# Attention of a hybrid decoder step: sample keys loaded in four strips and turned by VectorE, half of the weight products on GpSimd

## The chip, the cores and the metric

The kernel runs on one NeuronCore of a Trainium2 chip. The engines are named as the profile names them: PE (TensorE, matmuls and transposes into PSUM), PEld (its weight loads), DVE (VectorE), ACT (ScalarE), POOL (GpSimd) and SP (SyncE, which here only issues DMAs). The DMAs of SP go into one queue (q1), those of POOL into another (q0), and both run on the core's 16 DMA engines. Time is device microseconds of one execution, from launch to the last output; lower is better.

## The reference, cut to what matters

One layer of a decoder: a combined projection, attention beside a recurrent branch, an output projection, then routed experts. The change lies in the attention. It is stick-breaking attention, for 2048 prompt positions and for 8 sample sequences of 4 new tokens that each read 4096 cached keys and values through a page table:

```python
PAST_LEN = 4096; PAGE_SIZE = 128; HEAD_DIM = 64; N_HEADS_A = 8; SEQ = 2048; DEC_BATCH = 8; DEC_SEQ = 4
def stick_breaking_block(q, k, v, bias, q_pos, k_pos):
    z = jnp.einsum('bqhd,bkhd->bhqk', q, k) * (HEAD_DIM ** -0.5) + bias[None, :, None, None]
    causal = k_pos[None, :] < q_pos[:, None]
    log_1m_beta = jnp.where(causal, jax.nn.log_sigmoid(-z), 0.0)
    tail = lax.cumsum(log_1m_beta, axis=3, reverse=True) - log_1m_beta
    w = jnp.where(causal, jnp.exp(jax.nn.log_sigmoid(z) + tail), 0.0)
    return jnp.einsum('bhqk,bkhd->bqhd', w, v)
```

All values are float32. One page holds 128 cached positions of 8 heads by 64, so it is 128 rows of 2 KB, 256 KB. The 8 sequences read 256 pages of keys and 256 of values. The kernel computes the products of (1 - sigmoid) by a scan with multiplication from the last key to the first.

## The kernel before

The program runs phase after phase: modulation, prompt projection, sample projection, attention, router and experts, final norm. Attention starts near 697 us and ends near 1511 us of the profiled execution. Within it every engine follows an order written out by hand; a loop over `n`, the tick, places the work, and semaphores tie the engines together.

**Prompt items.** There are 320 items, one for each pair of heads, tile of 128 queries, chunk of up to 512 keys and parity of the head; one is started per tick. For item n, PE makes scores into `zb` (L1291); ACT makes two sigmoids of them, `leave` (L1135) and `take` (L1137); DVE scans `leave` into `left` (L1253, `TENSOR_TENSOR_SCAN`), with the start value put into `left` by a memset or a copy of one column (L1150, L1152); one tick later DVE multiplies `take` by `left`, the weights (L1159); PE transposes the weights in four blocks into a bank of `tb` (L1304); ACT copies them to `wT`, and DVE does so for every fourth item (L1067, L1168); PE multiplies them with the values (L1326). Four buffers each of `take`, `leave` and `left` let four items be under way.

**Sample units.** The sample's work is spread over the same ticks in 16 units of 19 ticks; position p within a unit says what stands where. A unit serves 4 sequences with 4 pages each, so 16 pages of keys. In the kernel before, SP loads key pages in groups of 4 into two slots `kp` (L953, L954; the trace calls the memory `w_out`, since `kp` and the value slots `vp` lie in it): a page is one DMA of 128 rows of 2 KB, one row per partition. PE transposes each group by 128x128 blocks into `tb`, 16 steps of 4 transposes per unit (L1339, at p = 0 to 15), ACT copies 13 of the 16 results to `kTs` (L1074), DVE the other three (L1175; `kTs` lies in `rowsP` and `rowsS`). At p = 17 PE makes the sample's scores from `kTs` (L1349); then sigmoids (L1087, L1088), a scan (L1200) and a product (L1203) follow, and one unit later PE transposes the weights (L1357) and multiplies them with value pages at p = 4, 7, 10, 13 (L1366). POOL loads the value pages (L1056) and otherwise has little to do.

**What SP queues.** Between key pages SP also queues zero fills of two scratch tensors, 32 pieces of `xs_d` (L972, two DMAs of 64 rows of 2 KB) and `ys_d` (L973, one DMA of 816 KB, written as 102 rows by 4 copies of 2 KB), and at a few units queries, keys and values of the next pair of heads (L964, L965, L968). A slot is loaded again when PE has transposed what was in it.

PE, DVE, ACT and POOL each execute in program order. An instruction that waits holds back everything behind it on its engine.

## Time and profile before

| | |
|---|---|
| median of 3 runs | 2825.01 us (2823.09 to 2826.18) |
| profiled execution | 2821.11 us, of which the span of instructions is 2819.6 us |
| PE busy | 2586.6 us, 92% of the span |
| DVE busy | 1379.9 us, 49% |
| ACT busy | 1055.4 us, 37% |
| POOL busy | 648.4 us, 23% |
| DMA moved | 577.06 MB, mean 205 GB/s |

Such a page gives the busy time of each engine and its share of the span. The shares average over phases with different limits, so the attention's stretch has to be read by itself: by the table of stretches, by the groups of instructions inside it, by who waited for whom, and by the DMA queues inside it. DMA share is the mean busy share of the 16 DMA engines; a packet is one contiguous piece that one DMA engine moves. "SPq" rows are the DMA issues of SP: how long the queue's processor was held by each.

### The profile page before, as it was taken

Reading aid. Unit: us, or ns where it says so; the run is one execution under the profiler, and the core shown is the slowest. Engines: PE = TensorE matmul, PEld = TensorE weight load, DVE = VectorE, ACT = ScalarE, POOL = GpSimd, SP = SyncE. Lnnn points to the kernel's source line nnn. Section 1 sums busy time; section 2 is a strip of 40 time slices with the busy share of each in tenths; the row PEclk is TensorE's granted clock in tenths of the full one; section 3 lists DMA queues with packets and bytes.
Section 4 is the critical chain, followed back from the end, with each engine's and each line's share of the span. In section 5 each row is a group of like instructions: output and inputs, shape, how many; then the busy total and the mean of one; then the engine's idle time right before and its main releaser. Section 6 shows DMA issues by size and latency. Waiting matters only on the chain. (4 is left out here: it accounts for less than half of the span.)

```text
span 2819.6 us, 64656 instructions
## 1 busy us (share of the span) xinstructions
PE 2586.6 (92%) x23589; PEld 1361.0 (48%) x23589; DVE 1379.9 (49%) x2816; ACT 1055.4 (37%) x1938; POOL 648.4 (23%) x918
## 2 busy tenths in 40 slices
PE   6999999996799899899998999789999998899978
PEld 3444444442455445454543555445555554555533
DVE  2151423333678788687886777522222222222228
ACT  2221314121677777687773222122222221122214
POOL 0202020101021211111111222343333333333333
PEclk9999999998899999999999999899999999999989
DMA  9011111126586766767675344399999789999947
GB/s 335 15 61 44 45 45 43 62 85 244 174 271 218 264 234 224 262 213 244 225 262 187 116 140 139 143 261 295 281 301 299 210 257 306 323 309 297 305 134 315
DMA packets 297027, 577.06 MB, mean 205 GB/s; under 512 B 80278, under 2 KB 96727, under 8 KB 292812
## 3 DMA queue, kind: packets, MB, share of 16 engines
q1 hardware_dynamic: 194472, 427.99, 47.4%
q0 software_dynamic: 102016, 146.26, 16.9%
q8 instruction: 116, 1.90, 0.3%
q14 instruction: 99, 0.81, 0.1%
q10 hardware_dynamic: 324, 0.10, 0.0%
HBM read 461.12 MB, written 112.29 MB: 203 GB/s over the span
## 5 line engine op out<-in xcount | busy, mean ns | idle before, releaser
L1253 DVE TENSOR_TENSOR_SCAN left<-leave,left 128x512 f32<-128x512 f32 (+3 forms) x320 | 358.4, 1120 | 134.9 <-ACT leave L1135 134.1
L442 PE MATMUL bank<-xnT,w_in 128*128 128x512 f32 x768 | 330.3, 592 | 0.0
L2056 DVE TENSOR_TENSOR sg<-sg,bank 128x128 f32<-128x128 f32 x160 | 46.0, 288 | 562.5 <-ACT sg L1992 561.3
L2023 PE MATMUL bank<-w,hT 128*32 128x256 f32 x5120 | 297.5, 380 | 1.5 <-issue 1.1
L1056 POOL DMA_DIRECT2D w_out<-in_cache_v x256 | 137.6, 538 | 660.9 <-issue 658.6
L1935 POOL DMA_DIRECT2D rowsP<-xs_d x328 | 218.0, 665 | 200.0 <-DMA rowsP<-xs_d 111.4
L2016 PE MATMUL bank<-w,o_sq 128*32 128x256 f32 x3840 | 218.0, 384 | 30.2 <-DVE o_sq L2051 23.2
L442 PEld LDWEIGHTS bank<-xnT,w_in 128*128 128x128 f32 x768 | 145.6, 190 | 181.8 <-issue 178.9
L1992 ACT ACTIVATE sg<-bank 128x128 f32<-128x128 f32 x160 | 44.4, 278 | 501.2 <-PE bank L2016 501.2
L1619 PE MATMUL bank<-w_out,w 128*128 128x512 f32 x512 | 227.7, 597 | 1.8 <-DVE w L1683 1.8
L442 PE MATMUL bank<-w_in,xnT 128*128 128x512 f32 x512 | 220.4, 592 | 0.0
L2023 PEld LDWEIGHTS bank<-w,hT 128*32 128x32 f32 x5120 | 160.1, 110 | 124.2 <-DVE hT L2060 25.7
L2016 PE MATMUL bank<-oT,o_sq 128*32 128x256 f32 x3712 | 205.8, 379 | 7.1 <-DVE o_sq L2051 7.1
L1304 PE MATMUL tb<-ident,take 128*128 128x128 f32 x1088 | 181.7, 284 | 29.5 <-DVE take L1159 25.7
L1135 ACT ACTIVATE leave<-zb,nbiasP 128x512 f32<-128x512 f32 (+3 forms) x320 | 204.6, 639 | 8.0 <-PE zb L1297 8.0
L1137 ACT ACTIVATE take<-zb,biasP 128x512 f32<-128x512 f32 (+3 forms) x320 | 207.3, 648 | 0.0
L1159 DVE TENSOR_TENSOR take<-take,left 128x512 f32<-128x512 f32 (+3 forms) x320 | 194.6, 608 | 15.5 <-DVE left L1253 0.4
L1949 POOL DMA_DIRECT2D ys_d<-y x164 | 115.6, 709 | 365.3 <-DMA ys_d<-y 180.8
L1291 PE MATMUL zb<-w 64*128 64x512 f32 (+3 forms) x640 | 164.1, 590 | 31.0 <-ACT take L1137 19.9
L1304 PEld LDWEIGHTS tb<-ident,take 128*128 128x128 f32 x1088 | 119.8, 142 | 146.7 <-issue 77.4
L1339 PE MATMUL tb<-ident,w_out 128*128 128x128 f32 x1024 | 159.9, 280 | 25.3 <-DMA w_out<-in_cache_k 15.7
L2016 PEld LDWEIGHTS bank<-w,o_sq 128*32 128x32 f32 x3840 | 125.2, 111 | 118.2 <-DVE o_sq L2051 26.3
(408 smaller groups left out, 3402.1 us busy)
## 6 DMA issues: line engine op xcount, KB each, us to landing
w_out<-in_cache_v POOLq DMA_DIRECT2D x256, 256.0 KB
w_out<-in_cache_k SPq DMA_DIRECT2D x256, 256.0 KB
w<-in_w SPq DMA_DIRECT2D x128, 512.0 KB, 17.4
w<-in_w SPq DMA_DIRECT2D x22, 2048.0 KB, 23.1
oT<-in_w SPq DMA_DIRECT2D x22, 2048.0 KB, 24.2
w_out<-in_w SPq DMA_DIRECT2D x20, 2048.0 KB, 25.7
ys_d<-zeros SPq DMA_DIRECT2D x32, 816.0 KB
ys_d<-y POOLq DMA_DIRECT2D x166, 128.0 KB, 7.8
```

The lines of the kernel that those rows point to most:

```text
L442: mm = pe.matmul(ps[:, :], w, m, start=(i == 0), stop=(i == len(parts) - 1))
L1135: act.activation(leave[n % 4][:, 0:cols], zb[n % 3][:, 0:cols], ACT.Sigmoid, scale=-SCALE, bias=keep["nbiasP"][:, head:head + 1]).then_inc ...
L1137: act.activation(take[n % 4][:, 0:cols], zb[n % 3][:, 0:cols], ACT.Sigmoid, scale=SCALE, bias=keep["biasP"][:, head:head + 1]).then_inc(s_ ...
L1159: dve.tensor_tensor(take[n % 4][:, 0:cols], take[n % 4][:, 0:cols], left[n % 4][:, 1:cols + 1], ALU.mult).then_inc(s_w, 1)
L1253: dve.tensor_tensor_scan(left[n % 4][:, 0:cols][:, ::-1], leave[n % 4][:, 0:cols][:, ::-1], leave[n % 4][:, 0:cols][:, ::-1], left[n % 4][ ...
L1291: mm = pe.matmul(zb[(n + par) % 3][:, 0:cols], qT[pair % 2][half, t * P:t * P + P], kT[pair % 2][half, c * GRP:c * GRP + cols], start=True ...
L1304: mm = pe.transpose(to[:, j * P:j * P + P], take[n % 4][:, j * P:j * P + P], ident[:, :])
L1339: mm = pe.transpose(to[:, i * P:i * P + P], kp[g % 2][:, i, f * P:f * P + P], ident[:, :])
L1619: mm = pe.matmul(pb[half][0:n, :], lhs, w_out[:, half, c, :], start=(c == 0), stop=(c == KC - 1))
L1935: return pool.dma_start(x_in[64 * half:64 * half + 64, buffer, u * (XW // 2):(u + 1) * (XW // 2)].rearrange("p a n -> p (a n)"), in_strips ...
L2016: mm = pe.matmul(h[u][q * Q:q * Q + Q, 0:2 * P], xT[:, c, u, :], w13[i][:, c, :, q * P:q * P + P], start=(c == 0), stop=(c == KC - 1))
L2023: mm = pe.matmul(yb[q * Q:q * Q + Q, u * (XW // 2):(u + 1) * (XW // 2)], hT[:, u, j, :], w2[i][:, j, q * (XW // 2):(q + 1) * (XW // 2)], s ...
```

## The change

**Key pages.** A page of keys gets a slot of its own (8 slots in place of two groups of 4). It comes in by four DMAs. Each takes 32 of the page's rows and lays the four column blocks of 128 (two heads by 64) one under the other: row r of the strip, column block s, goes to partition 32 s + r. So a strip DMA moves 128 pieces of 512 bytes in place of rows of 2 KB, and a page takes 512 pieces. SP waits on a count of pages that DVE has turned (`s_kd`), no longer on PE's transposes.

**Turning.** DVE turns a page by one instruction that transposes every 32x32 block of the 128x512 page (`k_turn`, at p = 0 to 15, one page per tick, with a wait on the page's landing). PE's 1024 transposes of keys and the copies of their results leave PE, ACT and DVE. `q_blk` and `kT_new` are laid out to match: the sample projection has one more copy on ACT, four more transposes on PE, and 16 small copies in place of 8 on DVE.

**Weights.** Products of `take` and `left` of odd items go to POOL (semaphore `s_wp`), even ones stay on DVE. POOL's loads of value pages are now placed in the same tick order, two pages at a time, between the products.

**Copies and start values.** ACT copies all transposed weights to `wT`. The scan takes its start value straight from the buffer of four items ago, over 513 columns whose last column of `leave` is one, so the one-column copies go away.

```diff
-        kp = [keep["w_out"][:, 0, PPC * i:PPC * i + PPC, :] for i in range(2)]
+        kp = [keep["w_out"][:, 0, i, :] for i in range(SLOTS)]
...
+                def emptied(u, p):
+                    sp.wait_ge(s_kd, 4 * PPC * u + p + 1)
...
                 for u in range(NU):
-                    for j in range(4):
-                        g = 4 * u + j
-                        if g >= 2:
-                            turned(sp, "k_turn", (g - 2) // 4, 4 * ((g - 2) % 4) + FC - 1)
-                        page(sp, "cache_k", kp[g % 2], s_kp[g % 2], u, j)
+                    for p, (j, i) in enumerate(PAGES):
+                        g = 4 * PPC * u + p
+                        if g >= SLOTS:
+                            emptied(*divmod(g - SLOTS, 4 * PPC))
+                        dst, landed, _ = k_page(u, p)
+                        src = cache["cache_k"][ds(page(sp, u, j, i), 1)]
+                        for strip in range(STRIPS):
+                            sp.dma_start(dst[:, strip * P:strip * P + P],
+                                         src[:, strip * Q:strip * Q + Q, :].rearrange("a t (s n) -> s (a t) n", n=P)).then_inc(landed, 16)
...
+                def weights(n):
+
+                    cols = item(n)[4]
+                    pool.wait_ge(s_tk, n + 1)
+                    pool.wait_ge(s_sc, n + 1)
+                    pool.tensor_tensor(take[n % 4][:, 0:cols], take[n % 4][:, 0:cols], left[n % 4][:, 1:cols + 1], ALU.mult).then_inc(s_wp, 1)
...
+                for n in range(TICKS):
+                    if n % 2 == 0 and 0 <= n - 1 < N:
+                        weights(n - 1)
+                    for late, samples in ((1, (0, 1)), (2, (2, 3))):
+                        u, p = place(n - late)
+                        if p in VALUES and 1 <= u <= NU:
+                            g = PPC * (u - 1) + VALUES.index(p) + 2
+                            if g < PPC * NU:
+                                v_pages(g, samples)
...
-                    if 0 <= n - 3 < N and (n - 3) % 4:
+                    if 0 <= n - 3 < N:
                         turn(n - 3)
...
-                    if p < 4 * FC and p not in (3, 7, 11) and 0 <= u < NU:
-                        k_turn(u, p)
...
+                        multiplied(n - 4)
+                        size, carry = GRP + 1, left[n % 4][:, 0:1]
+                    dve.tensor_tensor_scan(left[n % 4][:, 0:size][:, ::-1], leave[n % 4][:, 0:size][:, ::-1], leave[n % 4][:, 0:size][:, ::-1],
+                                           carry, ALU.mult, ALU.bypass).then_inc(s_sc, 1)
...
                 def k_turn(u, p):
-                    turned(dve, "k_turn", u, p)
+                    rows, landed, count = k_page(u, p)
+                    j, i = PAGES[p]
+                    dve.wait_ge(landed, count)
                     if u:
                         turned(dve, "scores", u - 1)
-                    dve.tensor_copy(kTs[p // FC][:, p % FC, :], bank("k_turn", u, p)[:, :]).then_inc(s_cd, 1)
+                    dve.transpose(kTs[j].rearrange("p f n -> p (f n)")[:, i * GRP:i * GRP + GRP], rows).then_inc(s_kd, 1)
...
-                    if 0 <= n - 1 < N:
+                    if 0 <= n - 1 < N and n % 2:
                         weights(n - 1)
...
-                def k_turn(u, p):
-                    j, f = p // FC, p % FC
-                    g = 4 * u + j
-                    if f == 0:
-                        pe.wait_ge(s_kp[g % 2], 64 * (g // 2) + 64)
-                    to = free("k_turn", u, p)
-                    for i in range(PPC):
-                        mm = pe.transpose(to[:, i * P:i * P + P], kp[g % 2][:, i, f * P:f * P + P], ident[:, :])
-                    mm.then_inc(s_t, 1)
```

How this moves instructions shows at two places. The first is SP's queue where the first eight key pages end and the ninth begins; `pages` is the page table, `w_out` the memory of the slots, and sizes are partitions by elements. The first piece is the kernel before (`p1_slab3` is the count of PE's transposes in this phase, `p1_sqs` the mark that POOL has set up its constants), the second the changed one (`p5_kd` is `s_kd`).

```order
L954 DMA w_out<-in_cache_k 128x512
L979 DMA v_new<-out_v_sample 16x512
L953 TENSOR_LOAD pages [waits p1_slab3,p1_sqs]
L953 ISA x2
L954 ISA
L954 DMA w_out<-in_cache_k 128x512
L953 TENSOR_LOAD pages
```

```order
L1019 DMA w_out<-in_cache_k 128x1x128
L1000 DMA v_new<-out_v_sample 16x512
L963 TENSOR_LOAD pages [waits p5_kd,p1_sqs]
L963 ISA x2
L1019 ISA
L1019 DMA w_out<-in_cache_k 128x1x128
L1019 ISA
L1019 DMA w_out<-in_cache_k 128x1x128
L1019 ISA
L1019 DMA w_out<-in_cache_k 128x1x128
L1019 ISA
L1019 DMA w_out<-in_cache_k 128x1x128
```

Where one load of the page number was followed by one DMA of 128 rows by 512 elements, it is now followed by four DMAs of 128 pieces of 128 elements, and the wait is on DVE's count.

The second place is DVE within the second unit, at ticks with full items (`p1_xns` says that `leave` is there, `p1_xTs` that `take` is, `p1_slab1` that the scan is done, `p1_slab2` that a weight product on DVE is done, `p1_slab6` that an earlier product with the values is done, `p1_slab3` PE's transposes as above, `p1_slab0` that the start value is there, `p5_wp` that a product on POOL is done, `p5_k5` and its neighbours that the key page of that slot has landed). Before:

```order
L1152 COPY left<-left 128x1 [waits p1_slab2]
L1175 COPY rowsP<-tb 128x512 [waits p1_slab3]
L1159 TENSOR_TENSOR take<-take,left 128x512 [waits p1_slab1,p1_xTs]
L1253 SCALAR_TENSOR_TENSOR left<-leave,left 128x512 [waits p1_slab0,p1_xns]
L1152 COPY left<-left 128x1 [waits p1_slab2]
L1168 COPY wT<-tb 128x4x128 [waits p1_slab6,p1_slab3]
L1159 TENSOR_TENSOR take<-take,left 128x512 [waits p1_slab1,p1_xTs]
L1253 SCALAR_TENSOR_TENSOR left<-leave,left 128x512 [waits p1_slab0,p1_xns]
```

And in the changed kernel:

```order
L1216 STREAM_TRANSPOSE rowsP<-w_out 128x512 [waits p1_slab3,p5_k5]
L1200 SCALAR_TENSOR_TENSOR left<-leave,left 128x513 [waits p1_slab2,p1_xns]
L1216 STREAM_TRANSPOSE rowsP<-w_out 128x512 [waits p1_slab3,p5_k6]
L1208 TENSOR_TENSOR take<-take,left 128x512 [waits p1_slab1,p1_xTs]
L1200 SCALAR_TENSOR_TENSOR left<-leave,left 128x513 [waits p5_wp,p1_xns]
L1216 STREAM_TRANSPOSE rowsP<-w_out 128x512 [waits p1_slab3,p5_k7]
```

Copies out of `tb` and of single columns have gone, every second product has gone to POOL, and a transpose that waits on a landing DMA stands ahead of the scan in each of a unit's first 16 ticks. (These rows call the scan SCALAR_TENSOR_TENSOR.)

## Rows read from the trace of the kernel before

**Rows 1.** Page: busy by engine and share of span; a group's busy, mean ns | idle

```profile
PE 2586.6 (92%) x23589; PEld 1361.0 (48%) x23589; DVE 1379.9 (49%) x2816; ACT 1055.4 (37%) x1938; POOL 648.4 (23%) x918
...
L1159 DVE TENSOR_TENSOR take<-take,left 128x512 f32<-128x512 f32 (+3 forms) x320 | 194.6, 608 | 15.5 <-DVE left L1253 0.4
```

**Rows 2.** Stretches: start:end, length, busy by engine, granted clock, DMA share, GB/s

```profile
697.00:1511.00 814.00, 721.81 (x5194) 392.30 (x5194) 643.78 (x1160) 599.46 (x1181) 138.87 (x261) 0.96 0.70 233
```

**Rows 3.** Waits of SP and of PE in the attention: total us, times, longest

```profile
SPq L953 <- PE tb L1339: 202.9, 44, 15.5
...
PE tb L1339 <- DMA w_out<-in_cache_k: 15.7, 5, 8.5
```

**Rows 4.** Groups by line and shape, 600 to 1500 us: busy, mean ns | idle before

```profile
L1339 PE MATMUL tb<-ident,w_out 128*128 128x128 f32 x1024 | 159.9, 280 | 25.3 <-DMA w_out<-in_cache_k 15.7 <-DVE wT L1168 7.0 <-ACT wT L1067 1.1
```

**Rows 5.** The same for DVE and ACT, 697 to 1511 us

```profile
L1168 DVE COPY wT<-tb 128x512 f32<-128x512 f32 x48 | 32.7, 680 | 0.0
L1152 DVE COPY left<-left 128x1 f32<-128x1 f32 x192 | 24.6, 128 | 0.0
L1175 DVE COPY rowsP<-tb 128x512 f32<-128x512 f32 x32 | 21.8, 683 | 3.2 <-PE tb L1339 3.2
...
L1074 ACT ACTIVATE rowsS<-tb 128x512 f32<-128x512 f32 x112 | 67.9, 606 | 5.2 <-PE tb L1339 4.6
```

**Rows 6.** The same for DVE and POOL over the whole span, other phases

```profile
L2051 DVE STREAM_TRANSPOSE o_sq<-o_rs 128x256 f32<-128x256 f32 x162 | 62.5, 424 | 81.6 <-ACT o_rs L1987 81.6
...
L617 POOL TENSOR_TENSOR gt<-gt,yb 128x2048 f32<-128x2048 f32 x4 | 18.0, 4512 | 0.6
```

**Rows 7.** SP's issues in order of time: start us, us, what

```profile
705.57 0.67 SPq L987 DMA_DIRECT2D s_gain<-in_norm_attn  x1
706.28 0.67 SPq L988 DMA_DIRECT2D s_bias<-in_sb_bias  x1
...
711.23 8.10 SPq L954 DMA_DIRECT2D w_out<-in_cache_k  x8
...
736.61 1.20 SPq L972 DMA_DIRECT2D xs_d<-zeros  x2
737.87 0.94 SPq L973 DMA_DIRECT2D ys_d<-zeros  x1
741.21 10.79 SPq L954 DMA_DIRECT2D w_out<-in_cache_k  x8
```

**Rows 8.** Line L954 by itself: duration in ns, least/median/longest

```profile
L954 SPq DMA_DIRECT2D w_out<-in_cache_k x256: 332/333/16706, 711.2 to 1449.2; - x128
```

**Rows 9.** DMA queues from 739.6 to 741.6 us: packets; share of 16 engines

```profile
DMA packets 110, 0.22 MB, mean 111 GB/s; under 512 B 2, under 2 KB 2, under 8 KB 110
...
q1 hardware_dynamic: 110, 0.22, 37.0%
```

**Rows 10.** The same from 1550.8 to 1551.3 us, while L1493 loads pieces of 512 bytes

```profile
DMA packets 306, 0.17 MB, mean 332 GB/s; under 512 B 10, under 2 KB 302, under 8 KB 306
...
q1 hardware_dynamic: 306, 0.17, 107.6%
```

**Rows 11.** The same from 1550.6 to 1551.9 us, that whole transfer with its ends

```profile
DMA packets 562, 0.34 MB, mean 258 GB/s; under 512 B 32, under 2 KB 544, under 8 KB 562
...
q1 hardware_dynamic: 562, 0.34, 81.6%
```

**Rows 12.** The same from 711 to 1450 us, with the issues by line

```profile
q0 software_dynamic: 18595, 60.92, 24.4%
...
w_out<-in_cache_v POOLq DMA_DIRECT2D x232, 256.0 KB
```

**Rows 13.** The same from 704 to 711 us, all engines busy

```profile
DMA packets 2569, 2.39 MB, mean 341 GB/s; under 512 B 299, under 2 KB 2247, under 8 KB 2569
```

**Rows 14.** PE in order of time: last key transposes, first matmul of the router

```profile
1462.66 0.60 PE L1339 MATMUL tb<-ident,w_out 128*128 128x128 f32 x4
...
1511.10 8.54 PE L1619 MATMUL bank<-w_out,xnT_s 128*32 128x512 f32 x16 [1.52 <-PEq L94]
```

More of the change, by code:

```diff
@@ L742, in _ @@
                 mm.then_inc(s["pT"], 1)
+                pe.wait_ge(s["pce"], 1)
+                for f in range(FC):
+                    mm = pe.transpose(ps["pC"][:, f * P:f * P + P], proj_c[:, f * P:f * P + P], ident[:, :])
+                mm.then_inc(s["pC"], 1)
                 modulation(0, 2, KC)
@@ L860, in attention_phase @@
     FIRST, WINDOW, TICKS = 3, 19, N + 8
+    PAGES = [(j, i) for j in range(4) for i in range(PPC)]
+    SLOTS, VALUES = 8, (4, 7, 10, 13)
     def place(n):
@@ L876, in attention_phase @@
             EVENTS.append((("w_turn", unit - 1), "act"))
-        if p < 4 * FC and 0 <= unit < NU:
-            EVENTS.append((("k_turn", unit, p), "dve" if p in (3, 7, 11) else "act"))
         if p == 16 and unit in (0, NY):
@@ L893, in attention_phase @@
         take = [k.sb(f"take{i}", [P, GRP]) for i in range(4)]
-        leave = [k.sb(f"leave{i}", [P, GRP]) for i in range(4)]
+        leave = [k.sb(f"leave{i}", [P, GRP + 1]) for i in range(4)]
         left = [k.sb(f"left{i}", [P, GRP + 1]) for i in range(4)]
@@ L922, in attention_phase @@
             k.sem(f"p5_{n}") for n in ("pg", "small", "vn", "band", "nb", "sw", "nw", "spv", "nv", "so", "os", "rs", "on"))
[L923 removed]
+        s_kp = [k.sem(f"p5_k{i}") for i in range(SLOTS)]
+        s_kd, s_wp = k.sem("p5_kd"), k.sem("p5_wp")
         s_vp = [k.sem(f"p5_v{i}") for i in range(2)]
@@ L947, in bank, with page, k_page, keys @@
             return tb[EVENT[name] % 3]
-        def page(eng, which, dst, sem, u, j):
-            first = (4 * (u // NY) + j) * NPAGES + (NY - 1 - u % NY) * PPC
-            for i in range(PPC):
-                number = eng.value_load(pages[0:1, first + i:first + i + 1], min_val=0, max_val=NPHYS - 1)
-                eng.dma_start(dst[:, i, :], cache[which][ds(number, 1)].rearrange("a p n -> (a p) n")).then_inc(sem, 16)
+        def page(eng, u, j, i):
+            at = (4 * (u // NY) + j) * NPAGES + (NY - 1 - u % NY) * PPC + i
+            return eng.value_load(pages[0:1, at:at + 1], min_val=0, max_val=NPHYS - 1)
+        def k_page(u, p):
+            g = 4 * PPC * u + p
+            return kp[g % SLOTS], s_kp[g % SLOTS], (g // SLOTS + 1) * (16 * STRIPS)
+        def keys(j, f):
+            return kTs[j].rearrange("p f n -> p (f n)").rearrange("p (b f r) -> p f b r", f=FC, r=Q)[:, f]
         with nc.Block() as block:
@@ L1010, in _ @@
                 w_out_d = io["w_out"][0].rearrange("(c p) n -> p c n", p=P)
-                turned(sp, "k_turn", NU - 1, 4 * FC - 1)
+                sp.wait_ge(s_kd, TURNED * PPC * NU)
                 sp.dma_start(keep["w_out"][:, 0, :, :], w_out_d[:, :, 0:512]).then_inc(sems["w_out0"], 16)
@@ L1046, in _, with v_pages @@
                 pool.drain().then_inc(s_band, 1)
-                pool.wait_ge(s_pg, 16)
-                for g in range(PPC * NU):
+                def v_pages(g, samples):
                     u, i = divmod(g, PPC)
@@ L1068, in turn @@
                                    ACT.Copy).then_inc(s_ca, 1)
-                def k_turn(u, p):
-                    turned(act, "k_turn", u, p)
-                    if u:
-                        turned(act, "scores", u - 1)
-                    act.activation(kTs[p // FC][:, p % FC, :], bank("k_turn", u, p)[:, :], ACT.Copy).then_inc(s_ca, 1)
                 def w_turn(u):
@@ L1227, in _ @@
                 dve.memset(left_n[:, TS:], 1.0)
+                for i in range(4):
+                    dve.memset(leave[i][:, GRP:], 1.0)
+                dve.drain()
                 first(0)
                 for n in range(TICKS + 1):
-                    if 0 <= n - 3 < N and (n - 3) % 4 == 0:
-                        turn(n - 3)
                     u, p = place(n - 1)
@@ L1408, in _ @@
                         w_turn(u - 1)
-                    if p < 4 * FC and 0 <= u < NU:
-                        k_turn(u, p)
                     if p == 16 and u in (0, NY):
```

89 lines of the change are left out of this document (44 added, 45 removed).

## The prediction

> **What bounds the kernel now.** The page's shares come first [rows 1]: PE is busy 92% of the span, but over all phases. The change touches one phase, so the table of stretches is read next: attention runs from 697 to 1511 us, 814 us, with PE busy 722, DVE 644, ACT 599, POOL 139, and the 16 DMA engines busy 70% of the time [rows 2]. PE is the fullest engine and waits little; what the reader should see there is that no engine and no transfer has been the limit alone. The waits say the same about the keys: SP waits 203 us for PE to empty a slot, while PE waits only 16 us for a key page to land [rows 3]. So keys arrive early today, DMA has slack, and about 160 us of PE's time goes into turning keys [rows 4]. The last keys are turned at 1462.7 and the router starts at 1511.1 [rows 14]; 48 us of work therefore follow the last key.
>
> **What the change takes away and adds on the engines.** PE loses the 1024 key transposes, 160 us of busy time [rows 4], and is left with about 562. ACT loses 208 key copies at 0.606 us, 126 us (112 of them stand in [rows 5], the 96 others are alike), and takes over DVE's 80 copies of weights, the 48 full ones at that price, so some 43 us with the 32 narrower ones: 599 - 126 + 43 = 516. DVE loses half of its 320 products (97 of 195 us [rows 1]), its 80 weight copies (48 full ones, 33 us, and 13 for the narrower), 48 key copies at 0.683 (33; 32 of them stand there) and 192 one-column copies (25) [rows 5], and gains 256 transposes of 128x512. The trace has DVE transposes of half that size at 424 ns [rows 6]; the bounds are 0.42 us (no more than that) and 0.85 (twice it), and I take 0.68, what DVE's full-width copies take [rows 5], 174 us. Sum for DVE: 644 - 201 + 174 = 617 (552 to 661). POOL gains 160 products; its one product in the trace is 4.51 us for 2048 columns, so 1.13 for 512 [rows 6], at most 181 us, on top of 139. None of these four sums reaches 722. If nothing else moved, attention would shrink.
>
> **What it does to the transfers.** A page becomes four DMAs. Two things follow, and both are priced from rows.
>
> First the spread over the DMA engines. From 739.6 to 741.6 us one transfer alone is moving, the zero fill of `ys_d` that SP issued at 737.87; its page of keys comes only at 741.21 [rows 7]. In these 2 us the 16 engines are 37.0% busy [rows 9], which is 5.9 of 16. That transfer is written as 102 rows by 4 copies, and 6 is the largest number up to 16 that divides 102; where transfers of 128 rows run, 341 GB/s move [rows 13], three times these 111. A strip DMA reads its source as 4 column blocks by 32 rows. If the outermost count sets the spread, 4 engines of 16 carry each strip. Bounds: 4 engines, or all 16. I take 4, because `ys_d` is the only odd-shaped large transfer in the trace and it behaves this way. Whether it is the same 4 for every strip, no row shows; I take the same, and the other case is a rival below. The Trainium skill, "DMA: Bandwidth & Descriptors", section "Why a DMA increments its semaphore by 16 and not by 1", says of DMAs issued by SP that they use the largest number of engines up to 16 that divides the slowest dimension of both sides, and always the lowest-numbered ones. By that page the strips would all lie on engines 0 to 3, under `ys_d` on engines 0 to 5; the 37.0% agrees with its count, and no run here shows which engines they are.
>
> Then the price on those four engines, up to the last key:
> - Keys: 256 pages x 4 strips x 128 pieces / 4 engines = 32,768 pieces of 512 bytes on each. From 1550.8 to 1551.3 us 302 of 306 packets are such pieces, and 1.076 x 16 x 500 / 306 = 28 ns each [rows 10]. 32,768 x 28 = 918 us. Bounds: 26 ns if the four longer packets took 192 ns each (4 KB at the 21.3 GB/s per engine of [rows 13]), 851 us; 30.2 ns with the transfer's ends counted (0.816 x 16 x 1300 / 562) [rows 11], 990 us.
> - Values: POOL's queue takes 24.4% of all engines from 711 to 1450, 180 us for 232 pages [rows 12]; the 240 pages ahead of the last unit's values make 187.
> - Zero fills queued ahead of the last key, 30 pieces: `ys_d` 408 packets / 6 engines = 68, at 0.370 x 16 x 2000 / 110 = 108 ns [rows 9], 7.3 us each, 220 us (196 at 21.3 GB/s); `xs_d` 60 x 64 / 16 packets at 108 ns, 26 us (20).
> - Queries, keys and values of three more pairs, 9.4 MB over all engines at 341 GB/s [rows 13], 28 us.
>
> The sum is 918 + 187 + 220 + 26 + 28 = 1379 us (1282 to 1451). Today the same count for each engine, with 256 x 8 rows of 2 KB, stays inside the 752 us that the keys take.
>
> Second, SP's own time. Eight pages took 8.10 us, 1.01 each [rows 7], of which 0.33 is the issue [rows 8], so 0.68 goes to fetching a page number. A DMA of SP with an odd, three-dimensional source is followed by the next after 0.71 us [rows 7]; bounds are 0.37 (a plain page issue and a gap) and 0.94 (`ys_d`). A page becomes 0.68 + 4 x 0.71 = 3.5 us, 256 pages 901 us, and 30 zero pieces at 2.2 us add 66: 967 us. It runs beside the 1379 and is hidden by them with 412 us to spare; without that cover it would be the limit itself.
>
> **The wait that decides.** `k_turn` on DVE now waits for the page's landing at each of a unit's first 16 ticks. Behind it on DVE stand the next scan and product; behind the scan stand POOL's product, PE's transposes and values, and ACT's next sigmoids, which wait for the scan of four items before. So when keys are late, everything is late. Eight slots let SP run ahead by half a unit, which keeps the DMA engines fed but does not add rate. Per unit the transfers need 1379 / 16 = 86 us; DVE needs 39, PE 35, ACT 32, POOL 20. All the engine savings are hidden under the transfers.
>
> Attention then ends at 711 (first key issue [rows 7]) + 1379 + 48 = 2138 us in place of 1511: 627 us later. The phases behind it do the same work as before, and the sample projection ahead of it gains a few small copies and transposes, 0 to 2 us, which I leave out. The profiled execution took 2821.1 us, span 2819.6; it becomes 3448, and since the runs' median lies 3.9 above it, **3452 us**. With the bounds of the sum, 3355 to 3524.
>
> **Rivals.**
> *Strips spread over different engines, SP the limit.* If the four engines change from strip to strip, or all 16 are used, each engine has 131,072 x 28 / 16 = 229 us of keys, 187 of values, 82 of `ys_d` on average, and 54 more, 552 in all, less than today's 752. Then SP's 967 us is the limit: attention ends at 711 + 967 + 48 = 1726, 215 us later, 3040 us; with 0.94 per issue (1203 us in all) 3276. For it: no row shows which engines are used. Against it: `ys_d` shows that SP does not spread such a shape.
>
> *Faster: strips are as cheap as pages.* If a strip is spread over all 16 engines and its issue costs 0.37 us, SP needs 256 x 2.16 + 66 = 619 us and the DMA engines 552. Then the engines decide: the fullest falls from 722 to 617, and with the same share of the stage busy (722 of 814) attention takes 696 us, 118 less, 2707 us. It decides only below (752 - 66 - 174) / 1024 = 0.50 us per strip issue, and for it speaks only the 0.33 of plain pages; the odd shapes in the trace lie at 0.67 and above [rows 7].
>
> *No change.* As the last one, but POOL's products and DVE's scans get in each other's way. If each of the 160 products held DVE for its whole 1.13 us, DVE's 617 would become 798 of 814: 2825 us. No row has both at once. The Trainium skill, "GPSIMD Engine Reference", "Specifications", says that GpSimd shares its interfaces to SBUF with VectorE when VectorE reads two SBUF inputs, as the scan does; by it this rival would be the likelier of the two, and under the forecast it would be hidden.
>
> **How the numbers follow.** The forecast has 0.82, SP as the limit 0.10, faster 0.05, no change 0.03. A measurement of this kernel can tell about 0.2% from no change. So faster 0.05, same 0.03, slower 0.92. The range should hold 8 in 10: the forecast's own 3355 to 3524 holds perhaps 0.7, so it is taken to 3560 for contention between the queues and down to 3100 to take in the upper half of the second case.
>
> **What would show it.** In the changed profile attention should be some 1440 us long with the DMA share near (4 x 918 + 16 x 241 + 6 x 220) / (16 x 1379) = 0.40 in place of 0.70. DVE's longest wait should be at the transposes for `in_cache_k`, SP should wait on DVE's count, and PE should be about 40% busy. Keys ending near 1680 with SP issuing without a pause mean the second case. An attention near 700 us with DVE fullest means that the spread was read wrongly; a DVE transpose far above 0.85 us, or a 512-byte piece far from 28 ns, would mean that a term was.

## The result, and the profile after

The changed kernel takes 3422.2 us (3418.7 to 3423.8 in three runs) against 2825.0: a ratio of 1.211, with a 95% interval of 1.2085 to 1.214, 597 us more. The profiled execution has a span of 3417.2 us. The forecast was 3452 us, with 3100 to 3560 as its range.

The page after begins with the shares of each engine, and in its slices of the span the granted clock, the DMA share and the rate. These answer to [rows 1]; the lines left out between are the slices of the engines.

```profile
PE 2670.7 (78%) x22569; PEld 1318.3 (39%) x22569; DVE 1392.9 (41%) x2604; ACT 996.5 (29%) x1811; POOL 812.1 (24%) x1078
...
PEclk9999999967777677777677778999799999999998
DMA  7010111533544444444444447333699998999967
```

PE fell from 92% to 78% of the span, and slices 9 to 24 hold a DMA share of 0.3 to 0.5 with a lowered clock (0.6 to 0.7). That stretch is the attention. Its key issues run from 712.5 to 2057.4 us, VectorE turns the last page at 2064, and the router's first matmul (line 1644) starts at 2109.7. So attention lasts 697 to 2110. In the table of stretches (start:end, length, busy by engine, clock, DMA share, GB/s), the first row covers all of it and the second 20 us in which nearly nothing but strips moves:

```profile
697.00:2110.00 1413.00, 802.06 (x4171) 345.70 (x4172) 654.68 (x943) 540.84 (x1055) 302.16 (x432) 0.74 0.45 134
879.00:899.00 20.00, 8.94 (x42) 4.36 (x44) 8.40 (x11) 6.16 (x12) 2.19 (x2) 0.66 0.24 68
```

Against [rows 2] the stretch has grown from 814 to 1413 us, and that is the whole loss. No engine is busy for more than 802 of the 1413 us, and the DMA share fell from 0.70 to 0.45. PE's busy time is above the old 722 although the key transposes are gone: at the lower clock each matmul takes longer (last section).

The waits of that stretch (total us, times, longest) give the order of who is late:

```profile
POOL take L1085 <- DVE left L1200: 846.3, 152, 13.2
ACT wT L1109 <- PE tb L1342: 780.9, 256, 15.0
...
PE tb L1342 <- DVE take L1208: 555.2, 122, 15.7
DVE rowsS L1216 <- DMA w_out<-in_cache_k: 445.0, 128, 13.0
...
DVE rowsP L1216 <- DMA w_out<-in_cache_k: 220.4, 92, 6.7
```

Read it from the bottom. VectorE waits 665 us for key pages to land. Everything above that pair waits for VectorE, or for an engine that waits for VectorE: GpSimd for its scan, PE for its product, ScalarE for PE. In the kernel before, PE waited 16 us for pages and SP waited 203 us for slots [rows 3]. Now SP waits for VectorE's count almost never:

```profile
SPq L963 <- DVE rowsS L1216: 8.7, 18, 0.8
SPq L963 <- DVE rowsP L1216: 8.1, 19, 0.8
```

The DMA queues of the same 20 us (packets, MB, share of 16 engines) give the reason, beside [rows 9 to 11]:

```profile
DMA packets 2729, 1.36 MB, mean 68 GB/s; under 512 B 77, under 2 KB 2729, under 8 KB 2729
...
q1 hardware_dynamic: 2729, 1.36, 24.1%
```

24.1% of 16 is 3.9 engines, and 0.241 x 16 x 20 us / 2729 = 28 ns for a piece. The strips run on four engines, at 68 GB/s.

On SP, line 1019 holds the strip issues, and line 963 the read of the page number (least, median and longest duration in ns):

```profile
L1019 SPq DMA_DIRECT2D w_out<-in_cache_k x1024: 537/564/10662, 712.5 to 2057.4; - x171
```

```profile
L963 SPq TENSOR_LOAD <-pages x256: 435/767/1455, 711.2 to 2053.4; - x128
```

In order of time, a group of 32 issues (eight pages) takes 34 to 43 us in mid attention; one of them (start, length):

```profile
1518.39 38.97 SPq L1019 DMA_DIRECT2D w_out<-in_cache_k  x32
```

That is 4.9 us a page. SP neither waits for slots nor rests: it is inside its issues, or between them, for the whole stretch. Some of its issues last far longer than the median of 0.564 us, up to 10.7 us; this text calls the time above the median the time that SP is held. Added up over the 1024 issues of the trace, which take 753 us in all, it is some 180 of the 1345 us from the first issue to the last. The other 1165 us are SP's own work.

### The profile page after: what moved, and what is told of

Its sections match the earlier page's. It is cut to its first block and busy times, and to the rows that moved or that the text cites. A ratio compares the mean times of both kernels' runs of the same rounds, so it can differ in the third digit from the quotient of the medians.

```text
span 3417.2 us, 64678 instructions
## 1 busy us (share of the span) xinstructions
PE 2670.7 (78%) x22569; PEld 1318.3 (39%) x22569; DVE 1392.9 (41%) x2604; ACT 996.5 (29%) x1811; POOL 812.1 (24%) x1078
## 5 line engine op out<-in xcount | busy, mean ns | idle before, releaser
L1342 PE MATMUL tb<-ident,take 128*128 128x128 f32 x1088 | 227.6, 339 | 575.2 <-DVE take L1208 555.2
L1342 PEld LDWEIGHTS tb<-ident,take 128*128 128x128 f32 x1088 | 143.4, 168 | 740.9 <-DVE take L1208 611.0
L1109 ACT ACTIVATE wT<-tb 128x512 f32<-128x512 f32 (+3 forms) x320 | 171.7, 537 | 780.9 <-PE tb L1342 780.9
L1200 DVE TENSOR_TENSOR_SCAN left<-leave,left 128x513 f32<-128x513 f32 (+4 forms) x320 | 364.5, 1141 | 72.9 <-ACT leave L1169 72.4
L1085 POOL TENSOR_TENSOR take<-take,left 128x512 f32<-128x512 f32 (+3 forms) x160 | 157.8, 986 | 855.2 <-DVE left L1200 846.3
L1216 DVE STREAM_TRANSPOSE rowsS<-w_out 128x512 f32<-128x512 f32 x128 | 91.1, 712 | 445.0 <-DMA w_out<-in_cache_k 445.0
L1329 PE MATMUL zb<-w 64*128 64x512 f32 (+3 forms) x640 | 213.9, 754 | 26.1 <-ACT take L1171 14.2
L1364 PE MATMUL ob<-wT,vv 128*64 128x256 f32 (+1 forms) x1152 | 209.3, 501 | 5.2 <-ACT wT L1109 5.2
```

The lines of the kernel that those rows point to most:

```text
L1109: act.activation(wT[m % 2][par][:, 0:cols // P, t % 2, :], bank("turn", n)[:, 0:cols].rearrange("p (j q) -> p j q", q=P), ACT.Copy).then_i ...
L1200: dve.tensor_tensor_scan(left[n % 4][:, 0:size][:, ::-1], leave[n % 4][:, 0:size][:, ::-1], leave[n % 4][:, 0:size][:, ::-1], carry, ALU.m ...
L1329: mm = pe.matmul(zb[(n + par) % 3][:, 0:cols], qT[pair % 2][half, t * P:t * P + P], kT[pair % 2][half, c * GRP:c * GRP + cols], start=True ...
L1342: mm = pe.transpose(to[:, j * P:j * P + P], take[n % 4][:, j * P:j * P + P], ident[:, :])
L1364: mm = pe.matmul(o[64 * par:64 * par + 64, q0:2 * P], vv[pair % 2][:, c * TPG + j, 64 * par:64 * par + 64], wT[m % 2][par][:, j, :, :].rea ...
```

## The experiments

**Theory.** Strips with an outermost count of 4 use four engines, always the same, and that sets the time. **Rivals:** SP's 1024 issues set it; or the rest of the change (products on GpSimd, copies on ScalarE, the scan that carries its column) does.

### 1. The same bytes, pieces and issues, with the count of 32 outermost

```
-for strip in range(STRIPS):
-    sp.dma_start(dst[:, strip * P:strip * P + P],
-                 src[:, strip * Q:strip * Q + Q, :].rearrange("a t (s n) -> s (a t) n", n=P))
+for block in range(STRIPS):
+    sp.dma_start(dst[Q * block:Q * block + Q, :].rearrange("r (x n) -> r x n", n=P),
+                 src[:, :, P * block:P * block + P].rearrange("a (x r) n -> r (a x) n", r=Q))
```

> The changed kernel with the same four DMAs per page cut the other way: each takes one column block of 128 and lays its 128 rows as 32 partitions by 4 strips, so the outermost count is 32 in place of 4. Bytes, pieces of 512 bytes, their places and the number of issues stay. Theory (a strip DMA runs on 4 of 16 engines, always the same, and these four are the limit): with 16 engines each has 8,192 x 28 ns = 229 us of keys and at most 690 us in all, SP about 0.68 + 4 x 0.4 to 0.6 per page = 584 to 790 us, so attention falls from 1397 us to 700 to 850 and the kernel to 2700 to 2860. Rival (pieces of 512 bytes are slow whatever engines move them, or SP's 1024 issues are the limit): it stays above 3000.

Measured 3020.2 us, ratio 1.070 (1.0673 to 1.0728). 402 of the 597 us are gone with nothing changed but the order of the dimensions. That order changes two things at once, though: the engines that a transfer runs on, and SP's own loop, as the rows below show; run 4 helps to tell them apart. And 3020 is far from 2825, and above what the theory gave (2700 to 2860); it lies in the rival's range, above 3000. The key issues still need 715.5 to 1651.8, 936 us. The waits on pages, then SP's issues, then its reads of page numbers:

```profile
DVE rowsS L1216 <- DMA w_out<-in_cache_k: 160.2, 57, 9.8
...
DVE rowsP L1216 <- DMA w_out<-in_cache_k: 29.7, 17, 5.3
```

```profile
L1019 SPq DMA_DIRECT2D w_out<-in_cache_k x1024: 316/317/11808, 715.5 to 1651.8; - x171
```

```profile
L963 SPq TENSOR_LOAD <-pages x256: 262/268/2007, 714.2 to 1649.2; - x128
```

VectorE still waits 190 us for pages, and SP waits only 12 us for VectorE. An issue now takes 317 ns in place of 564 and the read of a page number 268 in place of 767, yet with the register steps around them, and with issues that are held, eight pages mostly take 24 to 26 us. SP takes 936 us, beside the 967 that the prediction's sum gave it. Some 140 of these 936 us are time held, by the same count as above, so SP is most of what is left and not all.

### 2. The zero fill off the four engines

```
-sp.dma_start(io["ys_d"][piece * Y_PIECE:piece * Y_PIECE + Y_PIECE, :].rearrange("(r t) (h n) -> r (t h) n", t=2, h=2),
-             zeros[0:Y_PIECE // 2, :].unsqueeze(1).to_broadcast([Y_PIECE // 2, 4, D // 2]))
+for at, rows, t in ((0, 96, 2), (192, 12, 1)):
+    first = piece * Y_PIECE + at
+    sp.dma_start(io["ys_d"][first:first + rows * t, :].rearrange("(r t) (h n) -> r (t h) n", t=t, h=2),
+                 zeros[0:rows, :].unsqueeze(1).to_broadcast([rows, 2 * t, D // 2]))
```

> The changed kernel, but each zero fill of ys_d (102 rows by 4) is issued as 96 rows by 4 plus 12 rows by 2, which by the divisor rule run on 16 and on 12 engines in place of 6. Theory (strips and the 6-engine fill lie on the same lowest engines): the four engines lose 68 - 24 - 2 = 42 packets of some 100 ns per piece, 30 pieces ahead of the last key, 126 us, less the extra issues of SP if these count: the kernel falls to about 3300 (3280 to 3340). Rival (the fill runs on other engines than the strips, or SP's issues are the limit): 3422 or, with 32 more issues of 0.7 us, 3445.

Measured 3329.0 us, ratio 1.178 (1.1753 to 1.180): 93 us less. The strips are untouched, so the fill stood in their way. The trace of the changed kernel shows it at work. From 1561 to 1566 us a fill and strips move together:

```profile
DMA packets 473, 0.72 MB, mean 144 GB/s; under 512 B 17, under 2 KB 163, under 8 KB 473
...
q1 hardware_dynamic: 465, 0.70, 38.4%
```

38.4% of 16 is 6.1 engines, about what the fill takes alone [rows 9]. On engines of their own the strips would come on top of that. Instead only 146 pieces of 512 bytes move in these 5 us, against some 660 per 5 us in the stretch of strips alone. So the fill's engines include those of the strips. That these are the lowest-numbered ones, as the Trainium skill, "DMA: Bandwidth & Descriptors", section "Why a DMA increments its semaphore by 16 and not by 1", has it, fits with this, but no row carries an engine's number. The 93 us lie 33 under the estimate of 126; the 32 more issues fall on SP.

### 3. More work for SP alone

```
 src = cache["cache_k"][ds(page(sp, u, j, i), 1)]
+page(sp, u, j, i)      # the page number read a second time, unused
```

> The changed kernel with each key page's number fetched twice by SP, which adds 0.68 us x 256 = 174 us to SP and nothing to any DMA engine. Theory (the four engines are the limit, and SP's issues wait in a full queue): SP's extra time comes out of that waiting, 3422 within 25. Rival (SP's own time for 1024 issues is the limit): 3422 + 174 = 3596.

Measured 3518.0 us, ratio 1.246 (1.2432 to 1.2481): 96 us more. Neither expectation holds. SP is not covered by the transfers, and it is not alone the limit. From the first issue to the last SP takes 97 us more, and its 1024 issues take 685 us in place of 753, that is 67 less. So the second read added some 164 us to SP's work (174 were expected); 67 came out of time in which SP was held, and 97 came out in the time. The reads show that the second of a page is the cheaper one: the first has a median of 768 ns, the second, right behind it, 267. Both together:

```profile
L963 SPq TENSOR_LOAD <-pages x512: 260/760/1481, 712.2 to 2152.2; - x171
```

The waits on pages grew by about as much as the time, from 665 to 764 us:

```profile
DVE rowsS L1217 <- DMA w_out<-in_cache_k: 494.5, 128, 13.7
...
DVE rowsP L1217 <- DMA w_out<-in_cache_k: 269.1, 101, 6.8
```

### 4. Strips as they are, a quarter of the pages issued elsewhere

```
+BY = ("sp", "sp", "sp", "act", "sp", "sp", "sp", "pool")     # page g by BY[g % 8]
-page number and four strips of every page on SP
+the same on SP, or on ScalarE or GpSimd two ticks after the slot's last page was turned
```

> The changed kernel with its strips as they are (outermost count 4), issued six by SyncE, one by ScalarE and one by GpSimd of every eight pages. Theory A (the four transfer engines alone set the time, and a SyncE that is relieved gains nothing): 3422 within 25 us. Theory B (SyncE's time and the four engines' add in part, 96 us for 174 us as when the page number was fetched twice): SyncE is relieved of a quarter of some 1000 us, so about 140 us less, 3250 to 3320. Theory C (SyncE alone): 250 us less, about 3170.

Measured 3321.0 us, ratio 1.175 (1.173 to 1.178): 101 us less, at the upper edge of theory B. It is the counterpart of run 3. With some 164 us added to SP, 96 were lost; with a quarter of the pages taken off, 101 are won. Part of SP's time is on the path even while four engines carry the strips.

The run also tells how much of run 1's 402 us was the spread. SP's issues are now:

```profile
L980 SPq DMA_DIRECT2D w_out<-in_cache_k x768: 537/610/13140, 714.9 to 1953.6; - x192
```

Added up they take 743 us, where 768 issues at the changed kernel's median of 0.564 would take 433. So SP is held for some 310 of its 1239 us, and its own work is some 930, about the 936 that it took in all in run 1. Still the kernel is 301 us slower than run 1. As an estimate, then, some 300 of the 402 us are the four engines', and up to 100 are SP's dearer loop; the issues that moved to ScalarE and GpSimd are a difference that this leaves out.

### 5. Count of 32 outermost, and a quarter or more of the pages issued elsewhere

The edit is those of runs 1 and 4 together; the second of the two gives ScalarE two pages of eight, GpSimd one.

> The kernel with the four key transfers of a page cut by column block (outermost count 32), but of every eight pages ScalarE issues one and GpSimd one, so that SyncE issues 768 of the 1024. Theory (with the transfers on all engines, SyncE's own time is what is left: 936 us for 256 pages, of which some 70 us are the zero rows and other loads, so 3.4 us a page): SyncE needs 192 x 3.4 + 70 = 720 us, attention ends 200 us earlier, 2800 to 2860. Rival (the transfers themselves, 131,072 pieces of 512 B, hold attention): no change against 3020, within 20 us.

Measured 2895.7 us, ratio 1.0242 (1.0225 to 1.0259), 124 us under run 1: SP's issues were most of what was left there. It stays 36 us above the upper end of the expectation. VectorE's waits for pages are down to 35 us:

```profile
DVE rowsS L1241 <- DMA w_out<-in_cache_k: 22.1, 7, 7.7
...
DVE rowsP L1241 <- DMA w_out<-in_cache_k: 13.0, 4, 6.2
```

> As the run before, but ScalarE issues two pages of every eight, GpSimd one, SyncE five. Theory: SyncE needs 160 x 3.4 + 70 = 615 us and no longer bounds; ScalarE has 535 + 64 x 2.9 = 720 us of its own; 2770 to 2850, and within 40 us of the run before. Rival (the transfers themselves): 3020 within 20 us.

Measured 2926.4 us, ratio 1.0355 (1.0334 to 1.0375): 31 us more, not less. SP now waits for VectorE, the first of these lines being 41.4 us in the run before, and VectorE waits 200 us for ScalarE's sigmoids (140 in the run before); the extra issues stand between these sigmoids on ScalarE:

```profile
SPq L964 <- DVE rowsP L1241: 133.5, 45, 17.5
```

```profile
DVE left L1225 <- ACT leave L1193: 200.5, 74, 14.2
```

In this run the relief for SP is paid on the engine that takes the issues.

### 6. The rest of the change without the keys

```
 keys as in the kernel before: one DMA a page, transposed on PE, copied by ScalarE and VectorE
 from the change: odd products on GpSimd, all copies of weights on ScalarE, scan with its own carry,
                  loads of value pages placed in tick order
```

> The rest of the change without the keys: key pages come in whole and are turned by PE as in the kernel before, while odd products are on GpSimd, ACT copies all transposed weights and the scan takes its start value from the earlier buffer. Theory: the loss is all in the keys' transfers, so nothing of it is here: PE keeps 722 us, DVE falls from 644 to 476, ACT rises from 599 to 642, and PE's stage changes little, 2800 to 2850. Rival (GpSimd's products and DVE's scans hold each other up, 160 x 1.1 us at worst): up to 2825 + 174 = 3000.

Measured 2853.7 us, ratio 1.0098 (1.0079 to 1.0117), 4 us above the theory's range. The rest is not the cause of the 597, but it is not a gain either: 29 us are lost although VectorE has less to do. The scans show it, and VectorE's own products beside them. By line and shape over the attention (busy, mean ns | idle before), first the kernel before, then this one:

```profile
L1253 DVE TENSOR_TENSOR_SCAN left<-leave,left 128x512 f32<-128x512 f32 x224 | 286.6, 1280 | 84.4 <-ACT leave L1135 83.9
...
L1159 DVE TENSOR_TENSOR take<-take,left 128x512 f32<-128x512 f32 x224 | 154.0, 688 | 8.9
```

```profile
L1190 DVE TENSOR_TENSOR_SCAN left<-leave,left 128x513 f32<-128x513 f32 x192 | 276.7, 1445 | 129.2 <-ACT leave L1159 128.6
...
L1198 DVE TENSOR_TENSOR take<-take,left 128x512 f32<-128x512 f32 x112 | 88.4, 789 | 10.2 <-DVE left L1190 0.5
```

### 7. Key pages as cheap as before, all else as changed

```
-four strips of a page on SP
+sp.dma_start(dst, src.rearrange("a p n -> (a p) n"))       # 128 rows of 2 KB, 256 issues
```

> The changed kernel with each sample key page brought in by one plain transfer (128 rows of 2,048 B, 256 issues on SyncE, all 16 engines) instead of four strips, and turned by VectorE as if it were in strips, so the keys come out in the wrong order: the same work on every engine, transfers as cheap as before. Theory (after the strips' four engines and SyncE's time, what is left is the computation itself, which the run with 768 issues on SyncE has nearly reached: VectorE then waited only some 35 us for key pages): 2830 to 2890. Rival (the issues that ScalarE and GpSimd took over in that run are what held it, and VectorE's turning is free, as the forecast has it with VectorE at 617 and PE at 562 us): the forecast's case of the gain, 2690 to 2760.

Measured 2850.2 us, ratio 1.0072 (1.0046 to 1.0098). The kernel leaves out the rearranging of the keys; the work on the engines is that of the change. This is the floor of the change with transfers that cost nothing extra, and it lies above the kernel before. So 3422 - 2850 = 572 of the 597 us belong to the strips, their transfers and SP's issues of them, and even without these the change as it stands had nothing to gain. Again the scan is long:

```profile
L1198 DVE TENSOR_TENSOR_SCAN left<-leave,left 128x513 f32<-128x513 f32 x192 | 280.0, 1460 | 75.8 <-ACT leave L1167 75.5
```

### 8. GpSimd's products back on VectorE, in both

```
-pool.tensor_tensor(...) for odd n, dve.tensor_tensor(...) for even n
+dve.tensor_tensor(...) for all n
```

> The rest of the change alone (keys as in the kernel before), and of that rest GpSimd's part undone: VectorE makes all 320 products of weights, GpSimd none; the scans that carry their column and ScalarE's copies stay. Theory (GpSimd's products stretch what VectorE does beside them: the 128x513 scan took 1,445 ns and VectorE's own 128x512 product 789 ns, against 1,280 and 688 ns before): the scan falls to 1,280 to 1,310 ns and the product to about 690, VectorE gains some 97 us of products and loses some 55 us of stretching, 2825 to 2870. Rival (the longer scan is the price of its 513th column or of its carry): it stays at 1,420 ns or more, VectorE is 97 us longer, 2870 to 2920.

> The kernel whose key pages come in plain (one transfer a page, so keys in the wrong order), and VectorE makes all 320 products of weights. Theory (the same stretching: the scan took 1,460 ns and VectorE's product 759 ns there): scan 1,290 to 1,320 ns, VectorE 692 + 97 - 55 = some 735 us, and it then sets attention: 2850 to 2910. Rival (what held that run at 2850 is the way over GpSimd, 1.15 us a product and PE waiting 140 us for it): 2790 to 2840.

With keys as before: 2811.5 us, ratio 0.9945 (0.9928 to 0.9963). With plain pages: 2813.4 us, ratio 0.9956 (0.9940 to 0.9972). GpSimd's products cost 42 us and 37 us. The scans of the two, in that order:

```profile
L1188 DVE TENSOR_TENSOR_SCAN left<-leave,left 128x513 f32<-128x513 f32 x192 | 246.2, 1282 | 70.9 <-ACT leave L1157 69.5
```

```profile
L1196 DVE TENSOR_TENSOR_SCAN left<-leave,left 128x513 f32<-128x513 f32 x192 | 245.5, 1279 | 39.7 <-ACT leave L1165 39.4
```

The same instruction with the same 513 columns falls from 1,445 and 1,460 ns to 1,282 and 1,279 when no GpSimd product runs beside it, and VectorE's 128x512 product falls from 789 and 759 to 691 and 659 ns. So the stretching comes from GpSimd, not from the 513th column. VectorE's transposes, which read one input, show none of it: 690 ns in run 7 and 694 in this run with plain pages. The times are below what the theories gave (2825 to 2870 and 2850 to 2910), and the second lies in its rival's range (2790 to 2840). So stretching is only part of the price: GpSimd's own product of about 1.15 us is also a link of the chain from scan to PE. In the run with plain pages and GpSimd's products PE waited for them:

```profile
PEld tb L1340 <- POOL take L1083: 94.2, 76, 6.8
...
PE tb L1340 <- POOL take L1083: 46.2, 35, 5.9
```

How the 42 us divide between the two was not measured.

The run with keys as before and all products on VectorE is the one version found, with the keys in their right order, that beats both kernels, by 0.5% (0.4 to 0.7). It keeps three things of the change: ScalarE's copies, the scan's carry and the order of the value loads.

### 9. Two more: the idea at its best, and the scan's carry alone

The first is run 5's split with all products on VectorE. The second is the kernel before with the scan that carries its column; its loads of value pages stand in tick order too, which its expectation does not mention.

> The key pages cut by column block on all 16 engines, issued six by SyncE, one by ScalarE and one by GpSimd of every eight pages, and all 320 products of weights on VectorE: the change's own idea (keys turned by VectorE, right order) without the three things that the runs so far priced. Theory (the three add up: the GpSimd product cost 42 us with the keys as before and 37 us with plain pages): 2896 - 40 = 2856, within 15 us, still over before. Rival (VectorE, then near 740 us, is late for the pages and the transfers' cost grows by as much): 2880 to 2900.

Measured 2894.4 us, ratio 1.0242 (1.0218 to 1.0265): no gain over run 5's 2895.7. The savings do not add up, and the rival's range (2880 to 2900) holds. Compared with plain pages and the same products (2813.4), the small pieces still cost 81 us. Pages are late again:

```profile
DVE rowsS L1239 <- DMA w_out<-in_cache_k: 51.7, 19, 9.8
...
DVE rowsP L1239 <- DMA w_out<-in_cache_k: 16.7, 4, 6.8
```

In the table of stretches the DMA share of its attention is 0.81, where plain pages (run 7, the second row) have 0.69 over the same stretch:

```profile
697.00:1550.00 853.00, 639.22 (x3963) 287.70 (x3967) 669.51 (x1064) 503.50 (x1001) 210.51 (x388) 0.87 0.81 211
697.00:1550.00 853.00, 666.94 (x4200) 297.09 (x4201) 692.46 (x948) 532.72 (x1056) 308.14 (x444) 0.92 0.69 226
```

How the 81 us divide between SP's remaining 768 issues, the 256 on ScalarE and GpSimd, and crowded DMA engines stays open.

> The kernel before with one thing of the change: the scan carries its own boundary column (no copy of it for 256 of the 320 scans); copies of turned weights shared between ScalarE and VectorE as before, all products on VectorE, keys as before. Theory (the copies that went to ScalarE cost nothing, since ScalarE waits for PE anyway, 97 us in the run with both): 2811 within 7 us. Rival (ScalarE's 43 us of copies delay its sigmoids, for which VectorE's scans wait 142 us): 2785 to 2803.

Measured 2821.8 us, ratio 0.9996 (0.9981 to 1.0011), so no difference from before, and neither expectation. The 0.5% of run 8 therefore needs ScalarE's copies as well, the only difference between the two kernels: they free VectorE of 80 copies, some 45 us. By which wait that shortens the time was not followed.

## Why the prediction was right, point by point

The 597 us split along the runs so:

| step | runs compared | us |
|---|---|---|
| scan's carry, order of the value loads and copies on ScalarE | before 2825.0, run 8 with keys as before 2811.5 | -13.5 |
| GpSimd's products | 2811.5, run 6 2853.7 | +42 |
| VectorE turns the keys in place of PE, pages plain | 2853.7, run 7 2850.2 | -3.5, within run 7's interval of 7 either way |
| 1024 issues of 512-byte pieces on 16 engines | 2850.2, run 1 3020.2 | +170 |
| strips (outermost 4) in place of column blocks (32): four engines in place of 16, and SP's dearer loop | 3020.2, after 3422.2 | +402 |

**The spread** was read rightly from `ys_d`'s shape. Strips keep 3.9 of 16 engines busy, and moving the count of 32 outermost took 402 us away, some 300 of them by the spread. That the engines are the same for all strips, for which no row of before spoke, does not follow from 68 GB/s among strips alone, since SP issues a strip about as seldom as four engines can move it. The packets of the trace do show it: in all but 23 of the 1345 us at most six of the 512-byte pieces are under way at once, although SP is held for some 180 us and so has strips waiting. In run 4, where the queues of SP and of ScalarE both carry strips, it is again all but 23 us; in run 1 more than six are under way for 288 of 936 us. That the fill shares these engines is shown by run 2.

**The price on four engines.** From first issue to last transpose the sum gave 1379 us; 712.5 to 2064.1 is 1352. A piece was put at 28 ns and is 28 ns among strips alone. The tail after the last key was put at 48 us and is 2109.7 - 2064.1 = 46. The two errors are 27 and 2 us; they make nearly all of the 30 us between 3452 and 3422. That it came out so near is in part luck. Over the whole attention a 512-byte packet lasts 29.7 ns on average and a value packet of 4 KB 219, against 192 before; with the durations of this trace the same sum gives some 1440 us, 90 more than passed. Packets of one engine overlap in such a count ([rows 10] reads 107.6%), so it overstates, while SP's own work, which the sum put at nothing, adds to the time.

**SP's 967 us "hidden with 412 to spare"** is the step that failed. Its terms were off both ways: a strip's issue takes 0.564 us, not 0.71 with its gap, but the page number, put at 0.68 us in all, takes 0.767 for its read alone, and the register steps of each strip (0.04 and 0.04 us, and gaps) were left out. From one page's read to the next it is 4.17 us in the median, not 3.5. So SP's own work is some 1165 us, not 967, and of the 412 us to spare some 215 were left. Worse is the word hidden. Run 3 shows that of 164 us added to SP 97 come out in the time, and run 4 that relief of SP comes out too, so the two do not simply run side by side. A likely way is that SP is held only where the queue is full, behind a fill above all, and that elsewhere the engines run dry while SP reads the next number; that is argued, not shown.

**SP as the limit**, at 3040 us, was a rival for other engines than four; run 1 is that case and took 3020. The nearness is luck in part: SP's own work there is some 800 us and not 967, and SP was held for the other 140. Its 0.5 us rule for the *faster* rival failed, though: run 1's issue costs 0.317 us, below the 0.50 at which that rival was to decide, and the kernel is still 7% slower, because eight pages mostly take 24 to 26 us and not 8 x 2.16 = 17.

**The engines.** PE's saving lay under the transfers, as forecast, but PE's 562 us was too low. In run 8 with plain pages, whose router starts at 1494.2, PE is busy 638 us at a clock near that of before:

```profile
697.00:1500.00 803.00, 637.80 (x4180) 288.53 (x4181) 699.59 (x1108) 532.73 (x1055) 142.97 (x284) 0.94 0.72 238
```

The 160 us of key transposes were a group's busy time. Groups count each matmul in full, a stretch counts overlapping ones once: the groups of PE in the attention of before add up to some 885 us, the stretch to 722. Taking a group away takes less than its row. A transpose of 128x512 on VectorE was put at 0.68 us and takes 0.71:

```profile
L1216 DVE STREAM_TRANSPOSE rowsS<-w_out 128x512 f32<-128x512 f32 x128 | 91.1, 712 | 445.0 <-DMA w_out<-in_cache_k 445.0
```

GpSimd's full product was put at 1.13 us and takes 1.14. What the sum put at nothing and the prediction named only as a rival, that GpSimd's product stretches what VectorE does, is real, 160 ns a scan in run 6 against run 8. It stayed under the transfers as the *no change* rival said it would (the 513-column scan takes 1,304 ns in the changed kernel), and stands free in runs 6 to 8. The Trainium skill, "GPSIMD Engine Reference", section "Specifications", says that GpSimd shares its SBUF interfaces with VectorE and contends with VectorE's instructions of two SBUF inputs; the scans (1,282 to 1,445 ns) and products (691 to 789 ns) agree. With this the *faster* rival had no ground: it took VectorE at 617 us, and with pages as cheap as plain ones run 7 had VectorE busy 692 us and took 2850, not 2707.

**What would show it.** Of the signs named, attention was 1413 us (1440), the DMA share 0.45 (0.40), VectorE's longest waits for data those on `in_cache_k` as said, PE's share 57% (40%, from the 562 that was too low and a clock that was not expected to fall). SP was to wait on VectorE's count and did so for 17 us only: the one sign that spoke, in this trace already, for an SP that is not covered.

## What to carry to other kernels

Look first at the outermost count on both sides of a transfer: here the same bytes in the same pieces, with 32 in place of 4 outermost, were 402 us apart, by the engines and by the price of the issue. Count an issuing engine's whole loop (number, registers, issue), and do not call it hidden because the engines behind it have a larger sum. Work moved to an engine that is idle is not free: half of VectorE's products on GpSimd cost 42 us, and VectorE's own instructions became longer.

## What the runs showed of the hardware that was not expected

**The read of a page number depends on what SP issued just before.** In run 1 the median is 268 ns, after the change 767, with the same instruction and the same 256 reads (both rows above). In run 3 the first of two reads, behind a strip, takes 768 ns, and the second, behind a read, 267. Strips as issues also cost more than column blocks, 564 against 317 ns, though both are three-dimensional with 128 pieces of 512 bytes. It is not the number of pieces: in run 2 SP's issue for the fill's 96 rows, 384 pieces, has a median of 657 ns, and that for its 12 rows, 24 pieces, one of 882. What it is was not tried.

**The clock fell where PE idled.** Over the attention the granted clock averaged 0.74, between its levels of 1.2 and 2.4 GHz, with PE busy 802 of 1413 us; before it was 0.96 with 722 of 814 [rows 2]. The transposes of weights (busy, mean ns, idle before) take 284 ns each in the kernel before and 339 in the changed one:

```profile
L1304 PE MATMUL tb<-ident,take 128*128 128x128 f32 x1088 | 181.7, 284 | 29.5 <-DVE take L1159 25.7 <-DVE wT L1168 3.3
L1342 PE MATMUL tb<-ident,take 128*128 128x128 f32 x1088 | 227.6, 339 | 575.2 <-DVE take L1208 555.2
```

It probably costs little here, since PE waits 575 us ahead of these matmuls (no run tests it), but a sum for PE that is taken from a busy stretch is too small for one that waits.
